# Order of ScalarE's work ahead of the latent softmax, the place of one weight split, and the count of unread products

**Profile.** One profiled execution on the slowest core, in us unless ns is written; L12 is line 12 of the kernel. 1 busy time (PEld: TensorE's weight loads), 2 busy tenths in 40 slices (PEclk: granted clock), 3 DMA queues, 4 the chain that ended last, 5 costly groups with the idle time before them and its releaser, 6 DMA issues.

```text
span 2454.5 us, 37113 instructions
## 1 busy us (share of the span) xinstructions
PE 2402.8 (98%) x14266; PEld 2080.2 (85%) x14266; DVE 1798.9 (73%) x2905; ACT 600.6 (24%) x1165; POOL 5.1 (0%) x12
## 2 busy tenths in 40 slices
PE   7999999999999999999999899999999999899998
PEld 5888889868888888888889688889899999898887
DVE  5888887345877767887666658787788776788876
ACT  4000002062111001111001434412266513325301
POOL 0000000000000000000000000000000000000000
PEclk9999999999999999999999999999999999999999
DMA  6555555301444443455554325555433312455553
GB/s 277 173 163 181 172 178 206 97 1 52 154 146 138 148 147 107 172 172 172 173 172 134 103 70 170 183 192 171 162 130 104 104 62 97 133 171 184 190 194 107
DMA packets 98489, 359.83 MB, mean 147 GB/s; under 512 B 10880, under 2 KB 12160, under 8 KB 96832
## 3 DMA queue, kind: packets, MB, share of 16 engines
q1 hardware_dynamic: 96480, 350.37, 43.2%
q0 software_dynamic: 848, 6.77, 0.7%
q10 hardware_dynamic: 1040, 1.05, 0.1%
HBM read 357.10 MB, written 1.05 MB: 146 GB/s over the span
## 4 chain that ended last, share of the span: by engine, by line
PE 92%; DVE 5%; ACT 1%; issue 1%; DMA 0%; SPq 0%; DVEq 0%; ACTq 0%
PE lin L2226 19%; PE lin L2227 19%; PE lin L2228 19%; PE lin L2238 9%; PE lin L2239 5%; PE pair L2534 2%; PE lin L2561 1%; PE lin L2242 1%; DVE wlo L1530 1%; PE pair L2948 1%; PE pair L2961 1%; PE lin L2248 1%; PE lin L2249 1%; PE lin L2250 1%; PE lin L2546 1%
## 5 line engine op out<-in xcount | busy, mean ns | idle before, releaser
L2226 PE MATMUL lin<-h_all,whi 128*128 128x512 f32 (+1 forms) x1904 | 663.6, 349 | 3.6 <-DVE wlo L1530 2.6
L1530 DVE TENSOR_TENSOR wlo<-raw_all,whi 128x1024 fp32r<-128x1024 f32 (+1 forms) x525 | 630.9, 1202 | 39.0 <-ACT whi L1290 16.4
L2227 PE MATMUL lin<-h_all,whi 128*128 128x512 f32 (+1 forms) x1904 | 656.4, 345 | 0.0
L2228 PE MATMUL lin<-h_all,wlo 128*128 128x512 f32 (+1 forms) x1904 | 656.4, 345 | 0.0
L2226 PEld LDWEIGHTS lin<-h_all,whi 128*128 128x128 f32 x1904 | 360.1, 189 | 53.1 <-issue 5.0
L2228 PEld LDWEIGHTS lin<-h_all,wlo 128*128 128x128 f32 x1904 | 360.1, 189 | 43.6
L2227 PEld LDWEIGHTS lin<-h_all,whi 128*128 128x128 f32 x1904 | 360.3, 189 | 42.8
L1529 DVE CAST whi<-raw_all 128x1024 fp32r<-128x1024 f32 (+2 forms) x396 | 267.3, 675 | 141.7 <-PE lin L2228 94.7
L1977 DVE CUSTOM_DVE_ANT_0 std_all<-raw_all,cond_rows 128x1024 f32<-128x1024 f32 x224 | 273.6, 1221 | 3.3
L2226 PE MATMUL lin<-a_all,whi 128*128 128x512 f32 (+1 forms) x716 | 253.8, 354 | 4.2 <-DVE a_all L952 2.0
L2227 PE MATMUL lin<-a_all,whi 128*128 128x512 f32 (+1 forms) x716 | 252.4, 353 | 0.0
(11 more groups left out here) (412 smaller groups left out, 3188.3 us busy)
## 6 DMA issues: line engine op xcount, KB each, us to landing
raw_all<-w_up SPq DMA_DIRECT2D x176, 512.0 KB, 3.9
raw_all<-w_mod SPq DMA_DIRECT2D x128, 512.0 KB, 3.3
raw_all<-w_down SPq DMA_DIRECT2D x64, 512.0 KB, 3.9
raw_all<-w_exp_up SPq DMA_DIRECT2D x64, 512.0 KB, 3.7
raw_all<-w_exp_down SPq DMA_DIRECT2D x32, 512.0 KB, 3.9
raw_all<-w_down SPq DMA_DIRECT2D x32, 384.0 KB, 3.5
raw_all<-w_b_qk SPq DMA_DIRECT2D x24, 512.0 KB, 3.4
raw_all<-w_b_conv SPq DMA_DIRECT2D x24, 512.0 KB, 3.3
```

The lines of the kernel that those rows point to most:

```text
L1530: dve.tensor_tensor(wlo[s][:, 0:n], r[:, 0:n], whi[s][:, 0:n].bitcast(F32), ALU.subtract)\
L2226: pe.matmul(out_, a, hi[n], start=start and n == 0, stop=False)
L2227: pe.matmul(out_, a, lo[n], start=False, stop=False)
L2228: ins = pe.matmul(out_, b, hi[n], start=False, stop=stop and n == len(cols) - 1)
```

**Timings so far.**

| | before |
|---|---|
| median of 3 runs (lowest, highest) | 2456.61 us (2455.2, 2459.24) |
| profiled execution: own time, span | 2456.33 us, 2454.5 us |
| TensorE (PE) busy | 2402.8 us (98%) |
| VectorE (DVE) busy | 1798.9 us (73%) |
| ScalarE (ACT) busy | 600.6 us (24%) |
| chain that ended last | PE 92%, DVE 5%, ACT 1%, issue 1% |
| DMA | 359.83 MB, mean 147 GB/s |

**Task.**

```python
# first block, second layer: latent attention (8 heads, 256 queries, 512 keys)
v = (c_kv @ w_uv).reshape(bb, nn, MLA_HEADS, MLA_V)
s = (einsum('bqhd,bkhd->bhqk', qn_b, k_nope) + einsum('bqhr,bkr->bhqk', qr_b, k_rope)) * scale
p = jax.nn.softmax(s, axis=-1)
o = einsum('bhqk,bkhd->bqhd', p, v)
...
# second block: every sublayer begins with
y = xf * lax.rsqrt(jnp.mean(xf * xf, axis=-1, keepdims=True) + EPS) * gain
# first: h @ w_in (attention and delta rule); then the experts:
h2 = rms_norm(x, norm_ffn[i])
x = x + hierarchical_moe(h2, ...)
```

**Patch.** In `mla`, ScalarE copies the first value unit, runs one Exp on a constant column, runs the first two exponentials, and only then copies the second value unit. TensorE waits for the second unit's copies behind the scores of items 2 and 3, ahead of the first transposes, where it had waited ahead of those scores. In `moe`, VectorE splits the fourth unit of the experts' weights behind the mean of the norm, where it had done so ahead of the last addition to `x`. In `attn_b`, `keep_busy` issues four products ahead of the wait for the squares, and nine behind the sums, where there were three.

```diff
@@ ScalarE
+                    if u == 0 and behind_first:
+                        behind_first()
                     if u >= 4 and u % 2 == 0:
                         high_part(groups, (u - 4) // 2, g0)
...
-                    for n in range(8):
-                        act.wait_ge(units_done, FIRST["mla_uv"] + n // 4 + 1)
-                        act.activation(W(M_V, 4, 1024)[:, n % 4, (n // 4) * 512:(n // 4 + 1) * 512], lin[:, n % 4],
-                                       ACT.Copy).then_inc(lin_read[n % 4], 1)
-                    softmaxes("mla")
+                    def copy_value_unit(j):
+                        act.wait_ge(units_done, FIRST["mla_uv"] + j + 1)
+                        for b in range(4):
+                            act.activation(W(M_V, 4, 1024)[:, b, j * 512:(j + 1) * 512], lin[:, b], ACT.Copy)\
+                                .then_inc(lin_read[b], 1)
+
+                    copy_value_unit(0)
+                    act.activation(small[:, 16:17], ones[:, 0:1], ACT.Exp)
+                    softmaxes("mla", behind_first=lambda: copy_value_unit(1))
...
@@ VectorE, norm
                 if n:
                     norm_mean(ph)
+                if ph == "moe":
+                    split_ahead("b_out", KT - 1)
                 dve.wait_ge(S("rstd_rows"), steps_before(n) + 1)
...
@@ VectorE, out_stage
-                    if j >= ahead:
+                    if j >= ahead and not (stage == "b_out" and j == KT - 1):
                         split_ahead(stage, j)
...
@@ TensorE, norm
                 else:
+                    if ph == "attn_b":
+                        keep_busy("b_qk", 4)
                     pe.wait_ge(S("squares_added"), 7 + 6 * n)
                     add_up(0, True, False)
                     keep_busy(AFTER_NORM[ph], 3)
...
                 ins.then_inc(S("sums_done"), 1)
                 if src != "load":
-                    keep_busy(AFTER_NORM[ph], 3)
+                    keep_busy(AFTER_NORM[ph], 9 if ph == "attn_b" else 3)
...
@@ TensorE, softmaxes
                     if aside:
                         aside(2 * (u + lead))
+                    if u == 1 and ahead_of_turns:
+                        ahead_of_turns()
                     if 1 <= u <= N // 2:
                         turn(2 * u - 2)
...
@@ TensorE, mla
-                    def last_values():
-                        value_unit(1)
+                    def values_copied():
                         for b in range(4):
                             pe.wait_ge(lin_read[b], READS["mla_uv end"][b])
 
                     value_unit(0)
                     pe.wait_ge(S("rope_done"), 5)
-                    panels("mla_o", SEQ, values_of=softmaxes("mla", behind_first=last_values))
+                    panels("mla_o", SEQ, values_of=softmaxes("mla", behind_first=lambda: value_unit(1),
+                                                                   ahead_of_turns=values_copied))
```

More of the change, by code:

```diff
@@ L1290, in wide_high, with softmaxes @@
                 act.activation(whi[u0 % SLOTS][:, :], raw[slot][:, :], ACT.Copy).then_inc(S("wide_high"), 1)
-            def softmaxes(*kinds, beside=None):
+            def softmaxes(*kinds, beside=None, behind_first=None):
                 items = [(k, i) for k in kinds for i in softmax_items(k)]
@@ L2511, in _, with softmaxes @@
             NORM_OF = {"up0": "ffn0", "up1": "ffn1", "up2": "ffn2", "up3": "ffn3", "exp_up": "moe"}
-            def softmaxes(*kinds, beside=None, behind_first=None):
+            def softmaxes(*kinds, beside=None, behind_first=None, ahead_of_turns=None):
                 items = [(k, i) for k in kinds for i in softmax_items(k)]
```

**Outcome.** The edit hardly moved the run time (-0.34%).

The changed kernel takes 2447.98 us (median of 7 runs, 2446.54 to 2449.94), the kernel before 2456.39 us beside it (7 runs, 2454.95 to 2459.24). The ratio is 0.9966 with a 95% interval of 0.9954 to 0.9977: 8.4 us less. The profiled execution took 2446.54 us, with a span of 2444.7 us where the kernel before had 2454.5 us. These two executions are 9.8 us apart, more than the medians, because the profiled one of the changed kernel is the fastest of its seven.

What follows compares the result with a forecast made beforehand. The prediction took TensorE to bound the kernel nearly everywhere, so only its waits can give time back. Terms of 6.06, 1.2 and 0.5 us summed to 7.8 us, giving 2448.9 us, between 2445.5 and 2452.8 us.

Steps and rivals of the forecast that it cites:

- the start of the softmax: Latent softmax, after the second value unit: TensorE's 4.34 us pause goes and slow scores lose 1.72 us, 6.06 us in all.
- the maxima were there in time: Latent softmax: the first maxima are ready from about 1389.6 us on, while ScalarE sits idle for 3.65 us.
- the table load and both exponentials fitted into ScalarE's idle time: Latent softmax: in the new order, table load and both exponentials fall into ScalarE's 3.65 us of idle time.
- the next scores followed directly at full clock: Latent softmax: next scores follow the value unit directly and cost about 2.9 us where they took 4.66 us.
- the copies ended ahead of the transposes: Latent softmax: the second unit's copies, 2.06 us, end ahead of the next scores and hold up no transpose.
- the risk named in the prediction: Copies hold the latent softmax's scores as before and six products run slowly, losing 1.5 us and more: about 2458 us.
- the weight split: Norm ahead of the experts: moving the split that delays VectorE's sum of squares saves up to 1.3 us, counted 1.2 us.
- the split just fits behind the mean: Norm ahead of the experts: behind the mean, the moved split just fits beside the root and the spreading.
- the additional products that nobody reads: Second block's norm: if six more products keep TensorE fast, the 2.08 us spreading falls by about 1 us; counted 0.5 us.
- products that run slowly and delay the spreading: Second block's norm: nine products take 3.84 us, ending about 1.5 us after the 1665.01 us at which the spreading began.
- The sum of 7.8 us: Whole kernel: 6.06 us at the latent softmax, 1.2 us ahead of the experts, 0.5 us at the second block's norm.

**Why the prediction was right.**

The main cause of the 8.4 us is the start of the latent softmax. There TensorE had waited 4.34 us for ScalarE, which copied the second value unit (2.06 us) and loaded the exponential's table (1.28 us) ahead of the first exponential, and the scores behind the pause took 4.66 us in place of 2.94 us, at a granted clock of 0.63 where it is 1.00 after the change. With this part of the change alone the kernel took 2451.51 us against 2456.99 us, a ratio of 0.9979 (0.9969 to 0.9988), and TensorE's lead (how much earlier the same instruction starts than in the kernel before) grew by 6.22 us at this place and was still there at the next block; with this part undone and the rest kept, it took 2455.32 us and paused for 4.34 us again.

- For the start of the softmax the prediction counted the pause of 4.34 us and 1.72 us of slow scores, 6.06 us; the lead grew by 6.22 us there in the changed kernel. The steps of this term held: the maxima were there in time, the table load and both exponentials fitted into ScalarE's idle time, the next scores followed directly at full clock, and the copies ended ahead of the transposes. With TensorE's wait for the copies left at its old place the pause was still 2.36 us, so the risk named in the prediction, that the copies hold the scores, was real, and the moved wait is what removes it.
- For the weight split that VectorE makes behind the mean of the experts' norm, and no longer ahead of the last addition to `x`, the prediction counted 1.2 us. This term was mis-sized: it measured 1.93 us in the changed kernel, and 1.9 us in each of the three other profiles with the moved split (the softmax's part undone, the unread products taken out, TensorE's wait left at its old place). The order of VectorE's work gave the 1.2 us that were counted: by so much the lead had grown when the sum of squares began on TensorE. What was not counted is that TensorE then kept its full clock through this norm, which brought the other 0.7 us: its second three unread products took 0.94 us in place of 1.63 us. The granted clock from 2110 to 2125 us was 1.00 in all four profiles with the moved split, and 0.89 and 0.77 in the two with the split at its old place (the kernel before, and the softmax's part alone). No run moved the split alone, so that the split is what kept the clock up is argued and not shown. One step failed outright: that the split just fits behind the mean. It ends 0.87 us after the spreading of the root, and the multiplications that read the spreading started about 0.75 us late.
- For the additional products that nobody reads, in the second block's norm, the prediction counted 0.5 us, as a middle between products at full clock and products that run slowly and delay the spreading; both cases occurred. In the changed kernel's profile the nine products took 2.29 us, TensorE stayed fast and the norm gained 1.75 us. With the softmax's part undone they took 3.89 us (the prediction had 3.84 us for that case) and held up the spreading by 1.4 us; even so the norm gained 0.50 us, because the spreading (1.08 us in place of 2.08 us) and the products behind it ran fast. With TensorE's wait at its old place they took 3.70 us, and the norm gained 0.49 us. With these products taken out the kernel took 2449.15 us, a ratio to the kernel before of 0.9964 (0.9950 to 0.9978) against 0.9966 (0.9954 to 0.9977) for the changed kernel: what they are worth on the mean stays open.

The sum of 7.8 us against 8.4 us is thus right in its main reason: 6.2 us are the pause and the slow scores behind it. That it came so close is in part luck. In the two profiled executions the three places gave 6.22 + 1.93 + 1.75 = 9.9 us, and TensorE's clock at two places where no line of the diff acts gave 1.31 us and took 1.44 us.

The Trainium skill, ScalarE: Activation LUTs, section What ACT_TABLE_LOAD costs, states about 1283 ns for a table load and about 1380 ns more for a drain with it. The trace agrees with the first, 1.28 us, and not with the second at this place: the load begins at 1386.94 us, 0.02 us after the copies ahead of it end, and the next activation starts at 1388.23 us, 0.01 us after its end.

**What to carry to other kernels.**

Where one engine idles for microseconds, read what the engine that it waits for did between the input's arrival and its own start: here work for another consumer and a table load stood in front of a short link of the chain, though the same engine had stood idle for 3.65 us just before that. Reordering that work gave 3.6 us here while TensorE's own wait for the copies stayed where it was, and 6.2 us with the wait moved along, so look at both programs. And a step moved out of one gap needs a place where nothing waits behind it: the split behind the mean still cost about 0.75 us.

**What the runs showed of the hardware.**

TensorE's clock is part of every such gain, and part of its uncertainty. The windows of 10 us each at the norm that heads the second block (stretch, its length, busy time of TensorE, its weight loads, VectorE, ScalarE and GpSimd with the counts, granted clock, DMA share, GB/s) of the kernel before:

```profile
1655.00:1665.00 10.00, 8.01 (x45) 5.99 (x43) 8.51 (x19) 0.20 (x1) 1.72 (x3) 0.90 0.74 229
1665.00:1675.00 10.00, 9.99 (x61) 9.57 (x62) 6.96 (x17) 3.96 (x8) 0.86 (x1) 0.76 0.34 117
```

of the changed kernel:

```profile
1655.00:1665.00 10.00, 9.74 (x68) 8.52 (x68) 8.07 (x22) 4.11 (x9) 0.86 (x1) 1.00 0.49 179
1665.00:1675.00 10.00, 10.00 (x88) 9.46 (x86) 7.27 (x11) 2.49 (x9) 0.00 (x0) 1.00 0.25 85
```

and of the changed kernel with the softmax's part undone:

```profile
1655.00:1665.00 10.00, 9.75 (x52) 8.05 (x51) 8.31 (x19) 0.21 (x1) 1.72 (x3) 0.89 0.72 238
1665.00:1675.00 10.00, 9.82 (x71) 9.01 (x70) 6.96 (x17) 3.99 (x8) 0.86 (x1) 0.94 0.29 108
```

A mean below 1.00 is a stretch at 1.2 GHz, half of 2.4 GHz, within the window. In the three profiles with the additional unread products the clock stayed up at this norm once and fell twice; in the three without them (the kernel before, the softmax's part alone, the products taken out) it fell each time, and for longer: over these 20 us the mean granted clock was 1.00, about 0.92 and about 0.92 with them, and 0.83 in each profile without them. In these six profiles, then, such products shortened the slow stretch, and did not surely prevent it.

The clock also fell where no line of the diff acts. The same kind of window, once near the start of the kernel before and once near the start of the changed kernel:

```profile
25.00:35.00 10.00, 9.06 (x58) 6.01 (x59) 5.22 (x17) 2.85 (x7) 0.00 (x0) 0.83 1.02 419
```

```profile
25.00:35.00 10.00, 8.95 (x66) 6.25 (x65) 5.83 (x17) 3.50 (x8) 0.00 (x0) 1.00 1.02 419
```

and, around the first products behind a pause of 2.00 us that TensorE makes in either kernel some 50 us ahead of the experts, in the kernel before (they start at 2069.39 us) and in the changed kernel (2060.03 us):

```profile
2065.00:2080.00 15.00, 13.00 (x109) 12.83 (x108) 9.60 (x14) 8.72 (x11) 0.00 (x0) 1.00 0.31 106
```

```profile
2055.00:2070.00 15.00, 13.00 (x97) 12.83 (x97) 7.87 (x11) 6.64 (x9) 0.00 (x0) 0.89 0.29 103
```

The first is the 1.31 us by which the changed kernel was ahead before any instruction that the diff touches; the kernel with TensorE's wait at its old place has 0.83 there like the kernel before. The second is the 1.44 us of lead that it lost between the second block's norm and the experts. It cost 1.5 us in each of the four profiles with the moved split, and is missing in the two without it (the kernel before, and the softmax's part alone, which has a slow stretch of the same cost some 80 us later). The moved split itself stands 50 us behind that place; whether it is by chance or follows from the edit was not tried and stays open. Either is nearly as large as what the moved split and the additional products gave, which is why those terms are read from the traces here and cannot be read from medians that are 1 to 2 us apart.

The Trainium skill, TensorE: Matmul & The Clock Gate, Part 1, has the clock in these two levels, set by how busy the array has been, and the point of its change as varying between runs of one kernel. The rows agree with the two levels; the place that was slow in one profile and not in another, with the same code, agrees with that variation; the rows do not show what set it off.
